# Third feed-forward layer: the rests of the weight tiles by an accumulating DMA instead of VectorE

### What is the reference?

```python
D_MODEL = 1024; D_FF = 2816; SEQ = 256; CTX_LEN = 256

def swiglu(h, w_in, w_out):
    g, u = jnp.split(h @ w_in, 2, axis=-1)
    return (jax.nn.silu(g) * u) @ w_out

# layer l = 1, first sub-layer; ada_in is RMSNorm with a modulated scale and shift
x  = x  + 0.5 * ada_gate(m_lat, 0) * swiglu(ada_in(x,  norm_w[l, 0], m_lat, 0), ffn_w_in[l, 0], ffn_w_out[l, 0])
xc = xc + 0.5 * ada_gate(m_ctx, 0) * swiglu(ada_in(xc, norm_w[l, 0], m_ctx, 0), ffn_w_in[l, 0], ffn_w_out[l, 0])
```

### Which lines change?

In the 22 up steps of the third layer ScalarE writes the negated rounded part into `w_lo`, then the rounded part into `w_hi`. GpSimd issues a DMA that adds the raw tile onto `w_lo`, waits for it and raises `lo_ready`. VectorE no longer makes these rests. GpSimd issues the last six tiles of the modulation weights between the two groups of rests instead of before them. Some start-up semaphores are merged into two counters, which frees names, and VectorE's loop over the first down steps has two steps taken out in front.

```diff
@@ pool_program
         pool_deltanet(pool)
-        with pool.Fori(0, (NADA - ADA_BEFORE_DN) // 2) as i:
+        with pool.Fori(0, (NADA - 6 - ADA_BEFORE_DN) // 2) as i:
             for b in range(2):
                 tile(ADA_BEFORE_DN + 2 * i + b, b)
+        pool_rests(pool, "up2a")
+        for t in range(NADA - 6, NADA):
+            tile(t, t % 2)
+        pool_rests(pool, "up2b")
         pool_retention(pool)
@@
+    neg_ready, rest_added = sem("neg_ready"), sem("rest_added")
+    ADDED = {"up2a": 0, "up2b": FA}
+    AFTER_ADDED = [R[name][1] + R[name][2] + 2 for name in ADDED]
+
+    def split_negated(act, s, slot, elems):
+        act.wait_ge(raw_ready[slot], 8 * (s - slot) + 16)
+        act.wait_ge(step_done, s - 1)
+        act.activation(w_lo[slot][:, 0:elems], w_raw[slot][:, 0:elems], ACT.Copy, scale=-1.0).then_inc(neg_ready, 1)
+        act.activation(w_hi[slot][:, 0:elems], w_raw[slot][:, 0:elems], ACT.Copy).then_inc(hi_ready, 1)
+
+    def pool_rests(pool, name):
+
+        def body(s, slot, r, ahead):
+            n = ADDED[name] + r
+            pool.wait_ge(neg_ready, n + 1)
+            pool.dma_start(w_lo[slot][:, 0:ahead], w_raw[slot][:, 0:ahead], accum_op=ALU.add).then_inc(rest_added, 16)
+            pool.wait_ge(rest_added, 16 * n + 16)
+            pool.wait_ge(hi_ready, s + 3)
+            if r == 0:
+                pool.wait_ge(lo_ready, s + 2)
+            pool.sem_inc(lo_ready, 1)
+        walk(pool, name, body, unrolled=True)
@@ act_up, after the silu
-            if ahead and not (isinstance(s, int) and s == 0):
+            if name in ADDED:
+                split_negated(act, s + 2, slot, ahead)
+            elif ahead and not (isinstance(s, int) and s == 0):
                 split_hi(act, s + 2, slot, ahead)
@@ split_lo
         dve.wait_ge(hi_ready, s + 1)
+        if isinstance(s, int) and s in AFTER_ADDED:
+            dve.wait_ge(lo_ready, s)
@@ dve_up
-                if ahead and not (isinstance(s, int) and s == 0):
+                if name not in ADDED and ahead and not (isinstance(s, int) and s == 0):
                     split_lo(dve, s + 2, slot, ahead)
@@ dve_down
-        walk(dve, name, body, skip=2 if norm else 0, tallies=() if streams is BOTH else ((order_v, 2),))
+        walk(dve, name, body, skip=2 if norm or name == "down2a" else 0, tallies=() if streams is BOTH else ((order_v, 2),))
```

More of the change, by code:

```diff
@@ L338, in build @@
     loaded = sem("loaded")
-    c_silu = sem("c_silu")
     norms = ["n00", "n01", "n02", "n10", "n11", "n12"]
@@ L378, in build @@
     c_cols_loaded, c_loaded = sem("c_cols_loaded"), sem("c_loaded")
-    const_loaded, mod_loaded, mod_biased = sem("const_loaded"), sem("mod_loaded"), sem("mod_biased")
+    const_loaded, mod_loaded = sem("const_loaded"), sem("mod_loaded")
     x_loaded = [sem(f"x_loaded{i}") for i in range(KD // 2)]
     ada00_ready = [sem(f"ada00_ready{k}") for k in range(KD)]
-    idle_set, even_squared, odd_squared = sem("idle_set"), sem("even_squared"), sem("odd_squared")
-    pair_summed = sem("pair_summed")
+    first_vector, first_scalar = sem("first_vector"), sem("first_scalar")
+    FIRST_VECTOR = {"eps": 1, "idle": 3, "biased": 4 + KD}
     def first_weights(k):
@@ L657, in act_modulate @@
             act.wait_ge(mod_loaded, 32)
-            act.wait_ge(mod_biased, 1)
+            act.wait_ge(first_vector, FIRST_VECTOR["biased"])
             for c in range(KD):
@@ L684, in scalar_program @@
         act.dma_start(norm_g[:], a["norm_g"]).then_inc(mod_loaded, 16)
-        act.wait_ge(sem("eps_set"), 1)
+        act.wait_ge(first_vector, FIRST_VECTOR["eps"])
         act.activation(warm_root[:], vecs[:, 2:3], ACT.Sqrt).then_inc(warmed, 1)
@@ L688, in scalar_program @@
             act.wait_ge(x_loaded[r // 2], 16)
-            act.activation(first_squares[:, r], x[:, r], ACT.Square).then_inc(even_squared, 1)
+            act.activation(first_squares[:, r], x[:, r], ACT.Square).then_inc(first_scalar, 1)
         act_root(act, "n00", 0, 1.0 / D)
         act.wait_ge(c_cols_loaded, 16)
-        act.activation(c_cols, c_cols, ACT.Silu).then_inc(c_silu, 1)
+        act.activation(c_cols, c_cols, ACT.Silu).then_inc(first_scalar, 1)
         split_hi(act, 0, 0, ELEMS[0])
         act.wait_ge(c_loaded, 32)
-        act.activation(silu_c[:], silu_c[:], ACT.Silu).then_inc(c_silu, 1)
+        act.activation(silu_c[:], silu_c[:], ACT.Silu).then_inc(first_scalar, 1)
         act_modulate(act, "n00")
@@ L1020, in vector_program @@
     def vector_program(dve):
-        dve.memset(vecs[:, 2:3], EPS).then_inc(sem("eps_set"), 1)
+        dve.memset(vecs[:, 2:3], EPS).then_inc(first_vector, 1)
         dve.memset(vecs[:, 3:4], 0.0).then_inc(sq_added, 1)
@@ L1024, in vector_program @@
             dve.memset(vecs[:, 4 + slot:5 + slot], 0.0).then_inc(acc_free, 1)
-        dve.memset(one_column[:], 1.0).then_inc(idle_set, 1)
-        dve.memset(idle_tile[:], 0.0).then_inc(idle_set, 1)
+        dve.memset(one_column[:], 1.0).then_inc(first_vector, 1)
+        dve.memset(idle_tile[:], 0.0).then_inc(first_vector, 1)
         for r in range(1, KD, 2):
             dve.wait_ge(x_loaded[r // 2], 16)
[L1029 to L1032, removed]
+            dve.tensor_tensor(first_squares[:, r], x[:, r], x[:, r], ALU.mult).then_inc(first_vector, 1)
+            dve.wait_ge(first_vector, FIRST_VECTOR["idle"] + r)
+            dve.wait_ge(first_scalar, r // 2 + 1)
+            dve.tensor_tensor(first_squares[:, r], first_squares[:, r - 1], first_squares[:, r], ALU.add).then_inc(first_vector, 1)
         dve_inverse(dve, "n00", 0)
@@ L1035, in vector_program @@
         dve.scalar_tensor_tensor(out=mod_tmp[:, 0], in0=mbias[:, KD:2 * KD], scalar=1.0, in1=norm_g[:, 0], op0=ALU.add,
-                                 op1=ALU.mult).then_inc(mod_biased, 1)
+                                 op1=ALU.mult).then_inc(first_vector, 1)
         dve.wait_ge(rstd_done, 1)
@@ L1060, in vector_program @@
         low(0)
-        dve.wait_ge(c_silu, 2)
+        dve.wait_ge(first_scalar, KD // 2 + 2)
         dots(1)
@@ L1323, in main @@
                 mm.then_inc(step_done, 1)
-        pe.wait_ge(c_silu, 1)
+        pe.wait_ge(first_scalar, KD // 2 + 1)
         pe.wait_ge(ada00_ready[0], 16)
@@ L1446, in tensor_program @@
     def tensor_program(pe):
-        pe.wait_ge(idle_set, 2)
+        pe.wait_ge(first_vector, FIRST_VECTOR["idle"])
         idle(pe, 20)
         for i in range(KD // 2):
-            pe.wait_ge(pair_summed, i + 1)
+            pe.wait_ge(first_vector, FIRST_VECTOR["idle"] + 2 * i + 2)
             for t in range(NT):
```

### What does the profiler show before the change?

The page is one execution under the profiler, slowest core; times in us unless marked ns, Lnnn a source line. Parts: engine busy times, 40 slices in busy tenths (PEclk is TensorE's granted clock), DMA queues, the critical chain, the costliest instruction groups (busy, mean ns, idle before and its releaser), DMA issues.

```text
span 1993.6 us, 27062 instructions
## 1 busy us (share of the span) xinstructions
PE 1966.2 (99%) x10127; PEld 1665.0 (84%) x10127; DVE 1289.4 (65%) x1816; ACT 747.9 (38%) x979; POOL 110.2 (6%) x166
## 2 busy tenths in 40 slices
PE   9999999999999999999999999999999999999998
PEld 7888888887789989888888888888887888888887
DVE  7877577875748876877678853363346542567676
ACT  5321222344565434322222333212235432635553
POOL 1010000000003300100001000000000000000000
PEclk9999999999999999999999999999999999999999
DMA  9555455622110003655555532343234422144543
GB/s 357 176 195 179 167 195 171 203 96 85 64 53 21 1 22 106 211 184 179 176 191 165 181 127 84 104 163 114 82 108 148 169 85 105 43 175 153 190 173 123
DMA packets 51450, 275.30 MB, mean 138 GB/s; under 512 B 6081, under 2 KB 6401, under 8 KB 31649
## 3 DMA queue, kind: packets, MB, share of 16 engines
q1 hardware_dynamic: 31536, 203.71, 29.2%
q0 software_dynamic: 19104, 69.41, 10.8%
q10 hardware_dynamic: 720, 0.95, 0.1%
HBM read 272.99 MB, written 1.05 MB: 137 GB/s over the span
## 4 chain that ended last, share of the span: by engine, by line
PE 90%; DVE 5%; ACT 3%; issue 1%; DMA 1%; SPq 0%; DVEq 0%; ACTq 0%
PE ps L1187 15%; PE ps L1189 15%; PE ps L1188 15%; PE ps L1424 6%; PE ps L1426 6%; PE ps L1425 6%; PE ps L1199 6%; PE ps L1200 3%; PE ps L2737 2%; PE ps L2738 2%; PE ps L2739 2%; DVE w_lo L775 1%; ACT w_hi L507 1%; PE ps L2246 1%; PE ps L2258 1%
## 5 line engine op out<-in xcount | busy, mean ns | idle before, releaser
L1187 PE MATMUL ps<-h_parts,w_lo 128*128 128x512 f32 (+1 forms) x1424 | 538.1, 378 | 3.5 <-DVE w_lo L775 2.2
L1189 PE MATMUL ps<-h_parts,w_hi 128*128 128x512 f32 (+1 forms) x1424 | 534.0, 375 | 0.0
L1188 PE MATMUL ps<-h_parts,w_hi 128*128 128x512 f32 (+1 forms) x1424 | 533.7, 375 | 0.0
L775 DVE TENSOR_TENSOR w_lo<-w_raw,w_hi 128x2048 fp32r<-128x2048 f32 (+3 forms) x189 | 392.4, 2076 | 184.6 <-ACT w_hi L507 184.5
L507 ACT ACTIVATE w_hi<-w_raw 128x2048 fp32r<-128x2048 f32 (+3 forms) x191 | 332.0, 1738 | 417.1 <-PE ps L1426 254.0
L783 DVE SCALAR_TENSOR_TENSOR ada_product<-ada_w,silu_c 128x1024 bf16<-128x1024 f32 x256 | 313.1, 1223 | 22.3 <-DVE ada_product L783 10.5
L1187 PEld LDWEIGHTS ps<-h_parts,w_lo 128*128 128x128 f32 x1424 | 268.1, 188 | 53.2 <-DVE w_lo L775 3.5
L1189 PEld LDWEIGHTS ps<-h_parts,w_hi 128*128 128x128 f32 x1424 | 268.0, 188 | 48.8
L1188 PEld LDWEIGHTS ps<-h_parts,w_hi 128*128 128x128 f32 x1424 | 268.2, 188 | 46.8
L519 ACT ACTIVATE sil<-ps 128x512 f32<-128x512 f32 x66 | 39.5, 598 | 481.3 <-PE ps L1189 481.3
L1424 PE MATMUL ps<-hid_parts,w_lo 128*128 128x512 f32 x468 | 182.1, 389 | 0.0
(11 more groups left out here) (368 smaller groups left out, 2569.7 us busy)
## 6 DMA issues: line engine op xcount, KB each, us to landing
w_raw<-in_w_up SPq DMA_DIRECT2D x88, 1024.0 KB, 4.8
ada_w<-in_ada POOLq DMA_DIRECT2D x128, 512.0 KB, 3.9
w_raw<-in_w_down SPq DMA_DIRECT2D x24, 768.0 KB, 4.3
w_raw<-in_w_ret_t SPq DMA_DIRECT2D x16, 1024.0 KB, 4.9
w_raw<-in_w_down SPq DMA_DIRECT2D x24, 640.0 KB, 3.9
w_raw<-in_w_ab SPq DMA_DIRECT2D x14, 1024.0 KB, 4.8
w_raw<-in_w_down SPq DMA_DIRECT2D x9, 1024.0 KB, 4.9
ada<-in_ada SPq DMA_DIRECT2D x8, 1024.0 KB, 22.2
```

Of the source, the lines that this page charges most:

```text
L775: dve.tensor_tensor(w_lo[parts_of(s, slot)][:, 0:elems], raw_of(s, slot)[:, 0:elems], w_hi[parts_of(s, slot)][:, 0:elems].bitcast(F32), AL ...
L1187: pe.matmul(out, lo, rhs_hi(k), start=first and k == 0, stop=False)
L1188: pe.matmul(out, hi, rhs_lo(k), start=False, stop=False)
L1189: mm = pe.matmul(out, hi, rhs_hi(k), start=False, stop=last and k == nk - 1)
```

### What were the times without the change?

| what | value |
|---|---|
| median of 3 runs | 1996.99 us (1993.93 to 1999.34) |
| span of the profiled execution | 1993.6 us |
| PE busy | 1966.2 us, 99% |
| DVE busy | 1289.4 us, 65% |
| ACT busy | 747.9 us, 38% |
| POOL busy | 110.2 us, 6% |
| chain that ended last | PE 90%, DVE 5%, ACT 3% |
| rests, DVE line 775 | 189 instructions, 392.4 us |
| rounded parts, ACT line 507 | 191 instructions, 332.0 us |

### What was expected?

The prediction took TensorE to bound the third feed-forward layer, so nothing makes it faster. Three waits, 5.0 + 0.7 + 1.1 = 6.8 us slower, gave 2003.8 us, range 1996 to 2036.

### Faster or slower?

Change in run time: +0.41%.

| | before | after |
|---|---|---|
| median | 1996.06 us (6 runs, 1993.93 to 1999.34) | 2004.74 us (6 runs, 2003.05 to 2005.68) |
| span of the profiled execution | 1993.6 us | 2001.4 us |
| PE busy | 1966.2 us | 1968.9 us |
| DVE busy | 1289.4 us | 1243.6 us |
| ACT busy | 747.9 us | 785.2 us |

The change is slower: ratio 1.0041, 95% interval 1.0029 to 1.0054, that is 6 to 11 us. The spans differ by 7.8 us.

What follows compares the result with a forecast made beforehand.

Steps and rivals of the forecast that it cites:

- first wait: After the layer's two close first steps: negation ends 1160.6, tile wanted about 1163.9, sum lands in 8.3 us; TensorE waits 5.0 us.
- VectorE's work: Third feed-forward layer: rests VectorE no longer makes were off the path, hidden behind TensorE; taking them away buys nothing.
- The regular steps: Regular up steps: 8.5 us left after the negation, the adding DMA lands in about 8.3 us, so they just fit.
- The doubling: Adding DMA: adding doubles the packets' time, 3.1 us a tile, since the destination is read too; an estimate.
- its base: Adding DMA's landing: starts from a plain 1 MiB load on the same queue, 5.2 us, before the adding's extra time.
- The two ends: Where shorter down steps follow: a 768 KB tile lands in some 6.9 us with adding; 0.7 and 1.1 us are missing.

### Why the prediction came out right, and which terms were off

The prediction was 2003.8 us, 6.8 us slower: a first wait of 5.0 us and two shorter ones of 0.7 and 1.1 us, and nothing in the other steps. The kernel became 8.7 us slower by the medians (6 to 11 by the interval), 7.8 us by the spans. The mechanism was right, but that the time came within 0.9 us is in part luck: the first product came 4.5 us late and not 5.0, the 1.75 us that were lost behind it were left out, and the median of three runs that the forecast started from, 1996.99 us, is 0.9 us above that of six.

- **Main cause.** One tile is late: the weights of the third up step of the layer. The first two up steps end only 5.8 us apart, and within that time ScalarE must negate the tile (1.9 us) and the DMA must add the raw tile onto it (7.3 us from issue to landing). TensorE stands idle for 4.4 us, and the step behind that is slow. With the rest of this one tile made by VectorE again, and 21 others left to the DMA, the time fell from 2004.7 to 1998.7 us. That is 6.0 of the 8.7 us; in the traces it is 6.3 of the 8.1 us that are lost in the layer (its second step had come 0.27 us earlier).
- **VectorE's work was worth nothing, as forecast.** VectorE lost 46 us of busy time and no step became shorter. An up step took 10.88 us before and after: TensorE is busy for all of it, and before the change the rest was ready some 6 us ahead.
- **The regular steps fit, as forecast, but barely.** The prediction left 0.2 us there. Measured, in a regular step of the changed kernel the DMA is issued at 1183.6 us and lands 6.9 us later, at 1190.5, and the step ends just before 1191.8: about 1 us was left, and the nine steps that followed lost nothing. With the three late rests made by VectorE and 19 left to the DMA the kernel took 1997.3 us, ratio 1.0007 (0.9998 to 1.0017) to before; in its trace one regular DMA took 8.1 us instead of 7.0, and its tile came 0.4 us late.
- **The doubling was right, its base was too high.** The prediction took a plain 1 MiB load from HBM on the same queue (5.2 us) and added one more packet time (3.1 us): 8.3 us. Copying from SBUF to SBUF without the adding landed in 4.2 us, with it in 7.0 us; the packets' time went from 2.7 to 5.1 us a tile; why it doubles, the runs don't show. So the DMA of the late tile landed in 7.3 us and not in 8.3, and the first wait is 4.4 us and not the 5.0 of the sum.
- **The term that was missing.** The sum took the wait alone and put nothing for what comes behind it. TensorE idled for 4.4 us, and about 1 us after it had begun again the granted clock was 0.50, the level of 1.2 GHz, until about 1172.2 us: products of 512 columns started 0.43 us apart instead of 0.23, which cost 1.6 us. The Trainium skill, in TensorE: Matmul & The Clock Gate, section "What's actually happening", says that "the default state is throttled, and activity releases the throttle"; the trace agrees: the clock fell after the idle stretch and rose again while products ran. With products that nothing reads put into the wait the clock stayed at 1.00 and that step ended 1.6 us earlier, in one execution, so the clock, and not the load running beside, made the products slow.
- **What the clock is worth is less than it costs there.** With products put into the wait, 1.3 us were lost again in the next two steps, since the next tiles are late as well: the first one's DMA starts together with the load that was held back and takes 11.2 us, 11.0 in the changed kernel, where the slow step hides it. Up to the fifth step 5.9 us were lost that way, and 6.3 in the changed kernel: a first product that comes 4.5 us late, and behind it either the clock or the next two tiles.
- **The two ends were right in place, and in size partly by luck.** Where up steps give way to shorter down steps, the prediction had 0.7 and 1.1 us, without rows for what each step had to spare; 1.0 and 0.85 us were measured, with waits of 0.7 and 0.5 us in them. It had a 768 KB tile land in some 6.9 us with the adding; the one at the first end landed in 6.4 us, the 640 KB tile at the second in 5.1 us. With products put into the first wait the first end cost only 0.3 us, where its DMA landed in 5.8 us. With the last rest of each group made by VectorE too, both waits were gone.

Shown by experiment: the one late tile, the two ends as the rest, and, in one execution each, the clock as the cause of the slow products and the price of the adding. Only read from the traces: that the 11 us transfer is slow because of the load beside it. Not settled: what the 19 regular steps cost in all (1.3 us by the medians, with -0.4 to 3.4 in the interval; 0.5 us in the trace), and why one of their DMAs took 8.1 us.

### What carries over to other kernels?

Before work is moved from an idle engine to a DMA, ask of each step how long it has between its trigger and its use; a regular step had about 1 us to spare here, and the shortest distance between two steps set the price. An engine that is 65% busy is no bottleneck if the path doesn't go through it. A wait of TensorE can cost more than its length: the one of 4.4 us cost 6.3 us here, the one of 1.9 us, with the adding left out of the DMA, 2.1 us. Look at the granted clock behind it, and at the transfers that start together once it ends.

### What did the runs show of the hardware?

- An adding DMA from SBUF to SBUF (float32 onto float32r, 128 rows of 8 KB) took 7.0 us from issue to landing, the same copy 4.2 us; the packets took 1.9 times as long, and GpSimd's issue 0.87 us instead of 0.53 us.
- Started together with a 1 MiB load on the other queue it took 11.0 us, and the load 6.5 us instead of 4.8; the copy took 8.6 us beside such a load. The Trainium skill, in DMA: Bandwidth & Descriptors, section "SWDGE vs HWDGE vs iDMA", says that an engine takes turns between its internal queues; these numbers are what sharing would give, but in no run here was that load alone taken away.
- After 4.4 us of idleness the clock fell, and it did so about 1 us after TensorE had begun again, the products before that having started 0.23 us apart; after 1.9 us (DMA without the adding) it did not fall. At the lower clock the spacing was 0.43 us. The Trainium skill, in TensorE: Matmul & The Clock Gate, section "Wait — 56ns, not 53.3ns?", gives 426.7 ns for 512 columns, and the trace agrees; at the full clock it gives 215.7 ns, where these float32r products start 227 ns apart.
